# RWKV chunk loop in a decoder layer: outputs in two banks by head parity, row halves in pairs, and the next chunk's inverse placed between the state's steps

### What is the reference?

```python
def step(S, inp):
    r_t, w_t, k_t, v_t, a_t, b_t = inp
    sa = jnp.einsum('bhij,bhj->bhi', S, a_t)
    S = S * w_t[:, :, None, :] + sa[..., None] * b_t[:, :, None, :] + v_t[..., None] * k_t[:, :, None, :]
    return S, jnp.einsum('bhij,bhj->bhi', S, r_t)
```

### What does the change do?

The outputs of a chunk go to two banks by head parity, `y{c}0` and `y{c}1`; the eight 64-row matmuls of a chunk come first, then the sixteen 128-row ones. `sa`, the chunk products and the diagonal blocks of the first stage (L879) issue their two row halves in pairs, each half to its own bank. Hm has two sets. The order on PE, ACT and DVE is written so that chunk c + 1's inverse lies between the steps of chunk c's state, and chunk c + 2's products behind it. POOL clears T for chunks 2 and 3 at other places. The count of matmuls stays as it is.

```diff
+        Hm_odd = new(256).rearrange("p (f n) -> p f n", f=4)
-        Hm = new(256).rearrange("p (f n) -> p f n", f=4)
+        Hms = (new(256).rearrange("p (f n) -> p f n", f=4), Hm_odd)
...
                 eng.tensor_tensor(S2, Sh, over_rows(1), ALU.mult)\
                     .then_inc(pl.done, pl.tick(f"sa_in{h}"))
+                if h == 0:
+                    clear_T(2)
                 eng.wait_ge(*at(f"sa_sum{h}"))
-                clear_T(2 + h)
                 eng.tensor_tensor(Sh, Sh, over_rows(0), ALU.mult)\
...
                 eng.tensor_tensor(S2, Sh, over_rows(4), ALU.mult)\
                     .then_inc(pl.done, pl.tick(f"yd_in{h}"))
+                if h == 0:
+                    clear_T(3)
                 eng.wait_ge(*at(f"yd_sum{h}"))
...
-                for i in range(2):
-                    ps = open_(f"lb{f}{i}")
-                    lo = i * HD
-                    for c in range(QT):
-                        mm(ps[:, c * P:(c + 1) * P], ARs[lo:lo + HD, 0, c, 0:P], BHs[lo:lo + HD, 0, c * P:(c + 1) * P], start=True, stop=True)\
+                pss = [open_(f"lb{f}{i}") for i in range(2)]
+                for c in range(QT):
+                    for i in range(2):
+                        lo = i * HD
+                        mm(pss[i][:, c * P:(c + 1) * P], ARs[lo:lo + HD, 0, c, 0:P], BHs[lo:lo + HD, 0, c * P:(c + 1) * P], start=True, stop=True)\
                             .then_inc(pe.done, pe.tick(f"lb{f}{i}"))
...
+                pss = [open_(f"{name}{c}{hg}{i}") for i in range(2)]
                 for fp in range(2):
                     f = hg * 2 + fp
+                    for i in range(2):
+                        lo = i * HD
+                        mm(pss[i][:, fp * 256:(fp + 1) * 256], (BH if name == "ln" else KH)[lo:lo + HD, f, c * P:(c + 1) * P], AR[lo:lo + HD, f, c, :], start=True, stop=True)\
+                            .then_inc(pe.done, pe.tick(f"{name}{c}{hg}{i}"))
...
+            def cross(c, n):
+                for hg in range(2):
+                    ps = open_(f"X{c}{hg}_{n}")
+                    eng.wait_ge(*at(f"T_in{c}" if n == LEVELS[0] else f"Ts{c}{hg}_{n // 2}"))
+                    for i in range(4):
+                        mm(side(ps[:, i * P:(i + 1) * P], n, 0), LNs[c % 2][:, hg * 4 + i, 0:P], side(Ts[c % 2][:, hg, i * P:(i + 1) * P], n, 0), start=True, stop=True)\
+                            .then_inc(pe.done, pe.tick(f"X{c}{hg}_{n}"))
+            def whole_inverse(c):
+                n, TTsb = LEVELS[0], TTs[c % 2]
+                for hg in range(2):
+                    ps = open_(f"T{c}{hg}", 4 + hg)
+                    eng.wait_ge(*at(f"Xs{c}{hg}_{n}"))
+                    for i in range(4):
+                        s_ = slice(i * P, (i + 1) * P)
+                        mm(ps[:, s_], TTsb[:, hg, s_], Xs[:, hg, s_], start=(i == 0), stop=True, skip_group_check=True)\
+                            .then_inc(pe.done, pe.tick(f"T{c}{hg}_{n}"))
+                    ps = open_(f"TT{c}{hg}", 6 + hg)
+                    for i in range(4):
+                        s_ = slice(i * P, (i + 1) * P)
+                        mm(ps[:, s_], Xs[:, hg, s_], TTsb[:, hg, s_], start=(i == 0), stop=True, skip_group_check=True)\
+                            .then_inc(pe.done, pe.tick(f"TT{c}{hg}_{n}"))
+            def last_inverse(c):
+                n, TTsb = LEVELS[1], TTs[c % 2]
+                for hg in range(2):
+                    ps = bank(f"TT{c}{hg}")
+                    eng.wait_ge(*at(f"Xs{c}{hg}_{n}"))
+                    eng.wait_ge(*at(f"TTs{c}{hg}_{n // 2}"))
+                    for i in range(4):
+                        s_ = slice(i * P, (i + 1) * P)
+                        mm(side(ps[:, s_], n, 1), Xs[:, hg, s_], side(TTsb[:, hg, s_], n, 1), start=False, stop=True, skip_group_check=True)\
+                            .then_inc(pe.done, pe.tick(f"TT{c}{hg}_{n}"))
...
+            def state_in(c):
 
                 eng.wait_ge(*at(f"aps{c}"))
                 eng.wait_ge(*at(f"Hm{c}"))
-                ps = open_(f"sa{c}")
-                for h in (0, 2, 4, 6, 1, 3, 5, 7):
-                    if h == 1:
-                        eng.wait_ge(*pe.latest())
-                    lo, f = (h % 2) * HD, h // 2
-                    mm(ps[:, h * HD:(h + 1) * HD], ApT[lo:lo + HD, f, :], Hm[lo:lo + HD, f, :], start=True, stop=True)\
-                        .then_inc(pe.done, pe.tick(f"sa{c}"))
+                pss = [open_(f"sa{c}{i}") for i in range(2)]
+                for f in range(4):
+                    for i in range(2):
+                        lo = i * HD
+                        mm(pss[i][:, f * HD:(f + 1) * HD], ApT[lo:lo + HD, f, :], Hms[c % 2][lo:lo + HD, f, :], start=True, stop=True)\
+                            .then_inc(pe.done, pe.tick(f"sa{c}"))
...
-                ps = open_(f"y{c}p")
-                for h in range(NH):
-                    lo, f = (h % 2) * HD, h // 2
-                    o = ps[lo:lo + HD, f * P:(f + 1) * P]
-                    mm(o, Hm[lo:lo + HD, f, :], AR[lo:lo + HD, f, c, P:2 * P], start=True, stop=False)\
-                        .then_inc(pe.done, pe.tick())
-                    mm(o, SA[:, h * HD:(h + 1) * HD], LN[:, place(h), P:2 * P], start=False, stop=False)\
-                        .then_inc(pe.done, pe.tick())
-                    mm(o, tmv[:, c, h * HD:(h + 1) * HD], MQ[:, place(h), P:2 * P], start=False, stop=True)\
-                        .then_inc(pe.done, pe.tick(f"y{c}p"))
+            def outputs(c):
+                pss = [open_(f"y{c}{i}") for i in range(2)]
+                for f in range(4):
+                    for i in range(2):
+                        lo = i * HD
+                        mm(pss[i][lo:lo + HD, f * P:(f + 1) * P], Hms[c % 2][lo:lo + HD, f, :], AR[lo:lo + HD, f, c, P:2 * P], start=(f == 0), stop=True, skip_group_check=True)\
+                            .then_inc(pe.done, pe.tick())
+                for f in range(4):
+                    for x, over_ in ((SA, LNs[c % 2]), (tmv[:, c, :], MQs[c % 2])):
+                        for i in range(2):
+                            lo, h = i * HD, 2 * f + i
+                            mm(pss[i][lo:lo + HD, f * P:(f + 1) * P], x[:, h * HD:(h + 1) * HD], over_[:, place(h), P:2 * P], start=False, stop=True, skip_group_check=True)\
+                                .then_inc(pe.done, pe.tick(f"y{c}p"))
+            for unit in range(4):
+                chunk_products(0, unit)
+            cross(0, 32)
+            whole_inverse(0)
+            for w in range(3):
+                rows_of_tokens(w, 1)
+            cross(0, 64)
+            for unit in range(2):
+                chunk_products(1, unit)
+            last_inverse(0)
+            for unit in range(2, 4):
+                chunk_products(1, unit)
+            without_state(0)
+            for c in range(QT):
+                more = c + 1 < QT
+                state_in(c)
+                if more:
+                    cross(c + 1, 32)
+                state_out(c)
+                if more:
+                    whole_inverse(c + 1)
+                outputs(c)
+                if more:
+                    cross(c + 1, 64)
+                for i in range(2):
+                    if c + 2 < QT:
+                        for unit in (2 * i, 2 * i + 1):
+                            chunk_products(c + 2, unit)
+                        for w in range(3)[i:1 + 2 * i]:
+                            rows_of_tokens(w, c + 2)
+                    if more and i == 0:
+                        last_inverse(c + 1)
+                if more:
+                    without_state(c + 1)
...
+            for c in range(QT):
+                if c + 1 < QT:
+                    for hg in range(2):
+                        inverse_kept(c + 1, hg, 32)
                 eng.wait_ge(*at(f"y{c}p"))
-                eng.activation(oT[:, 4:8, c * P:(c + 1) * P], bank(f"y{c}p").rearrange("p (f n) -> p f n", f=4), ACT.Copy)\
-                    .then_inc(ac.done, ac.tick(("free", f"y{c}p")))
+                for i in range(2):
+                    lo = i * HD
+                    eng.activation(oT[lo:lo + HD, 4:8, c * P:(c + 1) * P], bank(f"y{c}{i}")[lo:lo + HD, :].rearrange("p (f n) -> p f n", f=4), ACT.Copy)\
+                        .then_inc(ac.done, ac.tick(("free", f"y{c}{i}")))
+                if c + 2 < QT:
+                    rows_of_tokens(0, c + 2)
+                if c + 1 < QT:
+                    for hg in range(2):
+                        inverse_kept(c + 1, hg, 64)
+                if c + 2 < QT:
+                    for w in range(1, 3):
+                        rows_of_tokens(w, c + 2)
+                if c + 1 < QT:
+                    without_state(c + 1)
...
+            def cross(c, n):
+                for hg in range(2):
+                    if n == 64:
+                        eng.wait_ge(*at(f"TT{c}{hg}_32"))
+                        eng.memset(side(Xs[:, hg, :], n, 1), 0.0)\
```

(37 more changed lines are left out.)

146 lines of the change are left out of this document (49 added, 97 removed).

### What does the profiler show before the change?

How to read it: one execution, slowest core, us unless ns; L and a number is a source line. 1 busy time by engine, 2 the same in 40 slices (tenths; PEclk the granted TensorE clock), 3 DMA queues, 4 the chain that set the end, 5 groups by cost and what they waited for, 6 DMA issues and landing times.

```text
span 1254.3 us, 18956 instructions
## 1 busy us (share of the span) xinstructions
PE 1134.7 (90%) x8028; PEld 990.4 (79%) x8028; DVE 540.9 (43%) x852; ACT 371.6 (30%) x675; POOL 232.7 (19%) x323
## 2 busy tenths in 40 slices
PE   5899899889987889999978598999999999999696
PEld 4798899844365556877866497999999999999596
DVE  2748772252414777633324925333333332221542
ACT  2533352231232456211113114323222221111531
POOL 5696602070005600232040000000000000000000
PEclk8899996989975799977766798999999999999899
DMA  8232345351003000700001021223323322222021
GB/s 216 71 101 62 104 108 169 111 145 36 0 1 151 34 2 1 167 9 1 1 9 39 18 71 65 83 86 102 101 70 100 101 92 88 90 90 90 25 68 68
DMA packets 95431, 92.37 MB, mean 74 GB/s; under 512 B 26094, under 2 KB 89780, under 8 KB 93940
## 3 DMA queue, kind: packets, MB, share of 16 engines
q1 hardware_dynamic: 83536, 66.17, 18.4%
q0 software_dynamic: 6304, 18.06, 4.6%
q10 hardware_dynamic: 5508, 6.95, 1.6%
HBM read 80.30 MB, written 12.94 MB: 74 GB/s over the span
## 4 chain that ended last, share of the span: by engine, by line
PE 80%; DVE 13%; ACT 2%; DMA 1%; issue 1%; POOL 1%; SPq 0%; ACTq 0%; DVEq 0%; POOLq 0%
PE psum L807 43%; PE psum L963 6%; PE psum L755 4%; PE psum L840 3%; PE psum L853 2%; PE psum L786 2%; PE psum L1262 2%; PE psum L1260 2%; PE psum L1175 2%; PE psum L1073 1%; PE psum L1194 1%; PE psum L1219 1%; PE psum L1119 1%; PE psum L1060 1%; PE psum L1264 1%
## 5 line engine op out<-in xcount | busy, mean ns | idle before, releaser
L807 PE MATMUL psum<-x_hi,w_hi 128*128 128x260 f32 x960 | 274.2, 286 | 12.6 <-DVE x_lo L1855 6.6
L807 PE MATMUL psum<-x_lo,w_hi 128*128 128x260 f32 x960 | 273.4, 285 | 0.0
L807 PE MATMUL psum<-x_hi,w_lo 128*128 128x260 f32 x960 | 272.4, 284 | 0.0
L807 PEld LDWEIGHTS psum<-x_hi,w_hi 128*128 128x128 f32 x960 | 182.2, 190 | 13.8 <-DVE x_lo L1855 7.0
L807 PEld LDWEIGHTS psum<-x_lo,w_hi 128*128 128x128 f32 x960 | 182.6, 190 | 0.1
L807 PEld LDWEIGHTS psum<-x_hi,w_lo 128*128 128x128 f32 x960 | 182.4, 190 | 0.0
L1848 DVE TENSOR_TENSOR w_lo<-ring,w_hi 128x2048 fp32r<-128x2048 f32 (+1 forms) x42 | 94.1, 2241 | 186.0 <-ACT w_hi L1387 186.0
L1387 ACT ACTIVATE w_hi<-ring 128x2048 fp32r<-128x2048 f32 (+1 forms) x42 | 78.4, 1868 | 119.0 <-PE psum L807 119.0
L807 PE MATMUL psum<-act_hi,w_hi 128*128 128x260 f32 x352 | 99.5, 283 | 0.0
L715 POOL DMA_DIRECT2D out_y_prompt<-arena x4 | 2.2, 540 | 524.7 <-DVE arena L2454 524.7
L807 PE MATMUL psum<-act_hi,w_lo 128*128 128x260 f32 x352 | 99.5, 283 | 0.0
(11 more groups left out here) (384 smaller groups left out, 2027.5 us busy)
## 6 DMA issues: line engine op xcount, KB each, us to landing
ring<-in_w_gate SPq DMA_DIRECT2D x11, 1024.0 KB, 5.3
ring<-in_w_up SPq DMA_DIRECT2D x11, 1024.0 KB, 5.3
ring<-in_w_down SPq DMA_DIRECT2D x8, 1024.0 KB, 5.1
ring<-in_w_in SPq DMA_DIRECT2D x14, 512.0 KB, 5.3
rwkv_factors<-arena ACTq DMA_DIRECT2D x4, 1024.0 KB, 7.1
ring<-in_cmp_w SPq DMA_DIRECT2D x4, 1024.0 KB, 5.4
arena<-rwkv_factors SPq DMA_DIRECT2D x4, 1024.0 KB, 9.6
ring<-in_w_ple_gate SPq DMA_DIRECT2D x4, 1024.0 KB, 5.1
```

What stands on the lines that cost most here:

```text
L807: mm(pss[h][:, 0:hi - lo], w[:, k, j * P:(j + 1) * P], x[:, k0 + k, lo:hi], start=(start and k == 0 and i == 0), stop=(stop and last))\
```

### How fast was the old version?

| | us |
|---|---|
| median of 3 runs | 1263.61 |
| lowest, highest | 1261.69, 1265.99 |
| profiled execution | 1256.04 |
| its span | 1254.3 |

### What was predicted before the run?

Sixteen shape changes per chunk were taken to make the RWKV outputs latency-bound. Stage 41 us, diagonal blocks 2 and products 1, less 3 for clock, made 41 off 1256.0: 1215, or 1222 at the median; range 1209 to 1236.

### What happened to the run time?

The kernel now needs 3.9% less time.

| | before | after |
|---|---|---|
| median, us | 1263.48 | 1215.41 |
| lowest, highest (4 runs each) | 1261.69, 1265.99 | 1212.56, 1216.16 |
| profiled execution | 1256.04 | 1216.11 |
| its span | 1254.3 | 1214.4 |

The changed kernel takes 0.9614 of the time before (95% interval 0.9591 to 0.9637), 48 us less. The forecast was 1222 us, with a range of 1209 to 1236.

What follows compares the result with a forecast made beforehand.

Steps and rivals of the forecast that it cites:

- Outputs: Each chunk's outputs: two changes of shape left instead of sixteen, so 3.9 us, not 13.3.
- the 0.25 us booked for a drain: Outputs: each change of shape was priced at 0.33 us of idle plus a 0.25 us drain of the surrounding matmuls.
- the outputs are a latency, repeated sixteen times a chunk, and no throughput: Outputs before: changes between 64-row and 128-row operands set their time, 1.66 us per head, 13.3 us for eight heads.
- State: State's step: its eight matmuls in pairs on two banks take 1.2 us instead of 2.26.
- Rival C: Chunk loop: mixed small tiles keep the lower clock for 15 to 25 us, giving 1237 to 1247 us; chance 0.12.
- The iterations: Interleaved chunk loop: iterations 0, 1 and 2 take 26.2, 32.5 and 20.7 us.
- The 2.4 us that this could have cost: Iterations: DVE's masks outlasting PE's products could add 1.2 us in each of two iterations; none was counted.
- The blocking in iteration 1: Iteration 1: POOL's run of six operations holds up DVE's copies and additions, 6.3 us, between 2 and 8.
- rival A: DVE slips between POOL's operations, or the tail is shorter; gains 6 to 13 us, 1209 to 1216; chance 0.18.
- The tail: Chunk 3's state to group norm: 22.8 us, PE idling some 13 us for ydt because POOL's second run needs sa_sum1.
- In front: Ahead of the loop: chunk 0's inverse loses its filler, so chunk 0's state starts 1.6 us later, at 535.8.
- the old wait of 9.4 us: PE's wait for a DMA before chunk 3's X: moving POOL's clearing of T removes it, with 12 us to spare.

Runs made afterwards that it cites:

- b_per_pair: The changed kernel with the outputs issued pair by pair, eight changes of shape per chunk: 1218.96 us, ratio 0.9681.
- b_per_head: The changed kernel with the outputs issued head by head in two banks, sixteen changes of shape per chunk: 1227.49 us, ratio 0.9742.
- a_pairs: The kernel before with only the row halves paired (diagonal blocks, chunk products, state), outputs as before: 1229.97 us, ratio 0.9788.
- c_state_pairs: The kernel before with only the state's matmuls paired by row halves and DVE's addition split for it: 1232.61 us, ratio 0.9775.
- c_state_single: The changed kernel with the state's matmuls unpaired again, in one bank with one DVE addition: 1224.99 us, ratio 0.971.
- a_all_in_order: All parts of the change in the old order of PE, ACT and DVE, without the interleaving: 1208.23 us, ratio 0.9619 to the kernel before.
- b_sums: The changed kernel with DVE's decode sums about one iteration earlier and POOL's clearing of T moved with them: 1192.77 us, ratio 0.9475.
- a_clear: The kernel before with only POOL's clearing of T for chunks 2 and 3 moved ahead of DVE's sums: 1256.18 us, ratio 0.9985.
- a_outputs: The kernel before with only the outputs changed (two banks, 64-row matmuls first) and ScalarE's copy in two halves: 1229.11 us, ratio 0.9774.
- c_other_pairs: The kernel before with only the diagonal blocks and chunk products paired by row halves, state and outputs as before: 1258.05 us, ratio 0.998.
- b_128_rows: The kernel before with each head's first output matmul reading all 128 rows, so no change of shape (different y): 1224.47 us, ratio 0.9744.

### Why was the prediction right, and where it was off?

**Outputs.** Two changes of shape for sixteen, 3.9 us predicted, 2.92 measured: right in kind, and priced 1.0 too high, in part since the idles are 0.17 us each at the upper clock and not 0.33; no run shows the 0.25 us booked for a drain by itself. The reading of the earlier trace rows, "the outputs are a latency, repeated sixteen times a chunk, and no throughput", is borne out in kind by b_per_pair. What failed is its price: I took 1.66 us a head as a property of the change of shape. It is 0.94 us of that at 2.4 GHz; the rest was the granted clock, 0.50, which I had in the earlier trace rows and took for a part of the same thing. Of the 10.4 us a chunk that the outputs lost, 4.6 are the changes (b_per_head) and 5.8 the clock (13.3 against 7.5 in a_pairs).

**State.** Paired in two banks: 1.2 us predicted, 1.11 measured. What I booked as a gain of 1 us a chunk keeps the clock up and alone is worth 29 us in the old kernel (c_state_pairs) and some 10 in the changed one (c_state_single). Rival C had the clock as a risk of the change; on the chip it was where much of the gain came from. My forecast came near because each of the two edits by itself takes more than half of what both give (29 and 28 us alone, 50 in a_all_in_order), and the sum counted those microseconds once, under the outputs. As far as the state goes that is luck, not foresight.

**The iterations.** Predicted 26.2, 32.5 and 20.7, measured 24.94, 30.78 and 19.23: 4.4 us less, 1.0 each from the outputs and 0.5 from the blocking; the last 1.0 us I can't assign to a row. The Trainium skill ("TensorEngine Tiling (Array Packing)", PSUM Bottleneck) says that behind a faster TensorE the copy out of PSUM may become the limit. The 2.4 us that this could have cost, and that I didn't count, did not appear: PE is busy through all of iterations 0 and 2.

**POOL.** The blocking in iteration 1 was booked at 6.3 us; the difference between iterations 1 and 0 is 5.84, and without the overlap (b_sums) it is 0.01. The working had each of Hd's product, two copies and two additions held to the end of a POOL operation, at 3.9, 6.2, 8.1, 10.6 and 12.9 us from the state's start. In the trace Hd (L2405) ends at 3.7 and both copies by 6.2, since the second got through; the second addition ends at 10.8. So DVE did slip in once, as rival A had it, and one POOL operation fewer held it up. What that saved went in part to the lower clock behind the wait, which the working booked elsewhere: the second half of T ended at 13.8 us for the 14.8 predicted, and at 7.9 for 8.2 in iteration 0.

**The tail.** Predicted 22.8 us from chunk 3's state to the group norm, with PE idle for 13; measured 21.94 and 12.74. (The working's parts from sa_sum1's end to ydt add up to 22.3 us, not its 22.6; 21.9 were measured.) The mechanism, a late sa_sum1, is shown by b_sums (7.78) and a_all_in_order (13.35).

**In front, and T.** Chunk 0's state came 3.0 us later than before for 1.6 predicted. Chunk 3's X waits for no DMA, as predicted. But booking the old wait of 9.4 us as a gain of its own has no support from a_clear.

**Small terms.** The diagonal blocks went from 1.64 us a group to 1.09 on the chain, 2.2 us in all, for 2. The product pairs gave 0.1 us for each group of sixteen instructions (2.00 us for 2.10), where 1 us in all was booked. The clock was booked at 3 us of loss. It cost 1.5 us in iteration 1's first half of T (578.61 - 575.22 = 3.39 us for the 1.88 of the second half) and 1.1 in chunk 3's outputs, where PE waits for `ydt` anyway, while the stage as a whole runs at a higher clock than before.

**The sum.** In the stage 130.4 us were predicted (26.6 + 1.6 + 79.4 + 22.8) and 126.55 measured. Profile against profile 41 us were forecast and 39.9 came (1256.04 to 1216.11): the stage gave 44.8, and 4.6 of that went in the part ahead of it, which no term had. That the two nearly cancel is luck. The forecast of 1222 is 6.6 us high because of the 7 us added for the median: the profile of before stood 7.4 us under its median, that of the changed kernel 0.7 above its own.

### What carries over to other kernels?

A busy engine at half its clock is two findings, not one: before a cost per instruction is read off such a stretch, ask what ran ahead of it, and price the stretch at both clocks. On float32 small tiles, pair the row halves in separate banks even where the step is only 2 us long, and group matmuls by shape, or at least put more of them into each round of shapes; the first of the two to be done takes more than half of what both together give. When work is moved across another engine's long run, move the trigger of that run too: the sums' place was worth some 20 us here, the interleaving itself 2 at most.

### What did the runs show of the hardware?

- With sixteen instructions in one row half at a time (2.26 us) the granted clock fell from 1.00 to 0.50, its lower level, within 5 us of their start in 21 of 24 chunks, for 3 to 34 us, even where PE had no idle time (c_state_single, 7 to 14 us). It didn't in every chunk: in the trace of a_outputs chunk 2's step H and outputs stay at full clock (0.34 us for L1252's four, 1.09 for the 64-row sixteen). With the halves alternating in two banks (1.11 us) it fell there in 2 of 32 chunks, and in none of a_pairs and c_state_pairs.
- At a change between 64-row and 128-row operands the weight load sat idle for 0.17 us at 2.4 GHz and 0.33 at 1.2. A round of two changes took 0.94 us and 1.66 us with six instructions in it (b_per_head, before), and 0.96 us at 2.4 GHz with twelve (b_per_pair).
- Outputs with such changes climb back from the lower clock in some chunks (two of four in c_other_pairs' trace) and not in others (none of four in that of before); without them the clock came back 1.3 us after their start in chunk 0 of b_128_rows.
- Of two DVE copies beside POOL's run the one that met an operation under way was held to its end (572.67 us); the other, done 0.36 us later, got through although POOL's next operation ran from 572.75 on. Undisturbed a copy takes 0.28 us.
